# Stick-breaking attention: the values of the preceding step ahead of the transposes of a step on TensorE

## What was changed

In every step n the values of step n - 1 are issued on TensorE ahead of the transposes of step n, no longer behind them. In steps 5, 9 and 13, the second steps of a new pair, the two dense groups stand ahead of these values as before, and so ahead of the transposes as well. All instructions, buffers and semaphores stay as they were.

```diff
                     if n + 2 < SBN:
                         z_scores(n + 2)
-                    sb_transpose(n)
                     if n % TT == 1:
                         for c in SB_FIRST.get(n, ()):
                             first_gated(c)
                     if n >= 1:
                         sb_values(n - 1)
+                    sb_transpose(n)
                 first_gated(11)
                 sb_values(SBN - 1)
```

## What the kernel has to compute

```python
def stick_breaking_attention(q, k, v):
    for i in range(T // SB_QBLOCK):                     # 4 blocks of 128 queries
        q0, q1 = i * SB_QBLOCK, (i + 1) * SB_QBLOCK
        z = jnp.einsum('bqhd,bkhd->bhqk', q[:, q0:q1], k[:, :q1]).astype(jnp.float32) * scale
        strict = k_pos[None, :] < q_pos[:, None]
        log_1m = jnp.where(strict, -jax.nn.softplus(z), 0.0)
        later = lax.cumsum(log_1m, axis=3, reverse=True) - log_1m
        w = jnp.where(strict, jnp.exp(jax.nn.log_sigmoid(z) + later), 0.0)
        outs.append(jnp.einsum('bhqk,bkhd->bqhd', w.astype(v.dtype), v[:, :q1]))
```

## Baseline

| | |
|---|---|
| time, median of 3 runs | 2786.37 us (2785.5 to 2794.73) |
| profiled execution: time, span | 2781.1 us, 2779.3 us |
| TensorE clock granted, mean | 0.997 of full speed |
| TensorE busy | 2724.6 us, 98% of the span |
| VectorE, ScalarE, GpSimd busy | 44%, 45%, 42% |
| chain that ended last, TensorE's share | 85% |

### Its profile

The page is one execution under the profiler, slowest core; times in us unless marked ns, Lnnn a source line. Parts: engine busy times, 40 slices in busy tenths (PEclk is TensorE's granted clock), DMA queues, the critical chain, the costliest instruction groups (busy, mean ns, idle before and its releaser), DMA issues.

```text
span 2779.3 us, 42749 instructions
## 1 busy us (share of the span) xinstructions
PE 2724.6 (98%) x15918; PEld 2277.4 (82%) x15918; DVE 1217.1 (44%) x2066; ACT 1264.0 (45%) x1929; POOL 1168.9 (42%) x470
## 2 busy tenths in 40 slices
PE   8999999999999999999999999999999999999999
PEld 6876788888888776888888889998887678889987
DVE  6265214555123564125554057770315521367731
ACT  5356335555245465345554254452426543444442
POOL 3303554434444215553444544455432235454453
PEclk9999999999999999999999999999999999999999
DMA  6200333332334101342332333322431123322332
GB/s 180 88 13 13 81 112 106 91 106 91 106 111 117 46 13 35 102 133 76 98 98 91 125 87 99 106 95 96 137 101 46 50 61 102 122 91 92 105 106 84
DMA packets 331000, 250.77 MB, mean 90 GB/s; under 512 B 36774, under 2 KB 298614, under 8 KB 330870
## 3 DMA queue, kind: packets, MB, share of 16 engines
q1 hardware_dynamic: 328392, 247.63, 29.2%
q10 hardware_dynamic: 2478, 1.39, 0.2%
HBM read 246.52 MB, written 2.70 MB: 90 GB/s over the span
## 4 chain that ended last, share of the span: by engine, by line
PE 85%; DVE 4%; ACT 4%; issue 3%; DVEq 2%; POOL 1%; SPq 1%; ACTq 0%; DMA 0%; POOLq 0%
PE pair L2054 66%; PE pair L2472 9%; PE pair L2291 1%; PE pair L2329 1%; PE pair L2175 1%; PE pair L2347 1%; DVE wlo L1720 1%; POOL sB L634 1%; PE pair L2164 1%; POOL wlo L603 0%; PE pair L2398 0%; DVE x L1351 0%; PE pair L2415 0%; ACT whi L1057 0%; POOL wlo L619 0%
## 5 line engine op out<-in xcount | busy, mean ns | idle before, releaser
L596 POOL TENSOR_TENSOR wlo<-raw,whi 128x2048 fp32r<-128x2048 f32 x163 | 759.6, 4660 | 967.0 <-ACT whi L711 947.2
L2054 PE MATMUL pair<-hh,whi 128*128 128x512 f32 x1600 | 628.3, 393 | 2.5 <-issue 1.5
L2054 PE MATMUL pair<-hl,whi 128*128 128x512 f32 x1600 | 624.3, 390 | 0.0
L2054 PE MATMUL pair<-hh,wlo 128*128 128x512 f32 x1600 | 623.9, 390 | 0.0
L711 ACT ACTIVATE whi<-raw 128x2048 fp32r<-128x2048 f32 x167 | 319.7, 1914 | 437.5 <-PE pair L2054 425.8
L2054 PEld LDWEIGHTS pair<-hh,whi 128*128 128x128 f32 x1600 | 301.2, 188 | 70.8 <-issue 5.9
L2054 PEld LDWEIGHTS pair<-hh,wlo 128*128 128x128 f32 x1600 | 301.2, 188 | 63.5
L2054 PEld LDWEIGHTS pair<-hl,whi 128*128 128x128 f32 x1600 | 301.3, 188 | 61.1
L603 POOL TENSOR_TENSOR wlo<-raw,whi 128x256 fp32r<-128x256 f32 x128 | 100.8, 824 | 276.2 <-ACT whi L711 194.6
L2472 PE MATMUL pair<-hh,whi 128*128 128x256 f32 x576 | 166.4, 289 | 2.5 <-DVE tmp L1748 2.2
L2472 PE MATMUL pair<-hl,whi 128*128 128x256 f32 x576 | 162.9, 283 | 0.0
(11 more groups left out here) (408 smaller groups left out, 5500.4 us busy)
## 6 DMA issues: line engine op xcount, KB each, us to landing
raw<-in_w_in SPq DMA_DIRECT2D x118, 512.0 KB, 3.9
raw<-in_w_up SPq DMA_DIRECT2D x88, 512.0 KB, 4.5
raw<-in_ffn_w_gate SPq DMA_DIRECT2D x44, 512.0 KB, 3.9
raw<-in_ffn_w_up SPq DMA_DIRECT2D x44, 512.0 KB, 4.6
raw<-in_w_down SPq DMA_DIRECT2D x40, 512.0 KB, 4.0
raw<-in_ffn_w_down SPq DMA_DIRECT2D x40, 512.0 KB, 4.0
raw<-in_w_out SPq DMA_DIRECT2D x24, 512.0 KB, 4.2
raw<-in_w_proj_nsa SPq DMA_DIRECT2D x16, 256.0 KB, 4.0
```

The costliest lines, as they stand in the source:

```text
L596: pool.tensor_tensor(wlo[:, s, :], raw[:, s, :], whi[:, s, :].bitcast(f32), ALU.subtract).then_inc(lo_ready, 1)
L2054: o = pe.matmul(out, l, r, start=start and first, stop=stop and last)
```

## Forecast, written ahead of the run

TensorE was not the only limit: every fourth step a chain across engines must close. Losses of 1.2, about 0 and 1.5 us made +2.7 us in each of two layers, +5.5 us: 2792 us, range 2784 to 2798.

## Timing with the edit

Change in run time: +0.22%.

| | before | change |
|---|---|---|
| median | 2785.31 us (20 runs) | 2792.98 us (20 runs) |
| range of the runs | 2779.03 to 2794.73 us | 2784.83 to 2799.15 us |
| ratio | | 1.0022, 95% interval 1.0014 to 1.0030 |
| profiled execution: time, mean granted clock | 2781.1 us, 0.997 | 2799.15 us, 0.991 |

The change makes the kernel slower by 0.22%, 7.7 us between the medians. The two profiled executions lie further apart, 18 us, since that of before is one of its faster ones and that of the change its slowest. Most of those 18 us are granted clock (summed over stretches of 5 us, what the clock lacks of full speed comes to about 27 us after and 11 us before), and lie in part ahead of the first instruction that moved: the chain reaches the last scores ahead of the transposes of step 0 at 240.09 us before and at 245.64 us after.

The account below looks back on a forecast made before the run.

Parts of the forecast that it names:

- the three terms: Per layer of the stick-breaking stage: 1.2 us lost up to step 8's sigmoids, about 0 next round, 1.5 us at the end.
- the waits at the end: End of the stage: values of steps 13 and 14 wait for copies of their own transposes, 1.5 us with issue gaps.
- the round from step 8: Steps 8 to 12: copy and gate sigmoid delay in the same way what TensorE gains, net about 0.
- The transposes of step 4: Step 4: wide values of step 3 now stand ahead of these transposes, put 0.7 us later.
- The sigmoids of step 8: ScalarE after step 5: later copy, then weight conversion, delay the sigmoids opening the next chain to about 261.6, 1.2 us lost.
- a gain that the prediction names: Steps 8 and 12: small values of the step before, 0.44 us, move into TensorE's wait ahead of the transposes.
- Behind the stage nothing is absorbed: After the stage: TensorE is the limit for 55.32 us, so none of the loss is absorbed.
- The strongest way to end clearly slower: Round from step 8 loses 1.2 us too, end 1.8 us: 4.2 us a layer, 2795 us; slower given 0.18.

## Looking back

### Why the forecast of a small loss was right, and where its sum was not

The main cause of the loss is step 13, the second step of the last pair of heads in each layer. There the transposes of the weights were moved behind two groups of dense products and the widest values (the product of the weights of step 12 with the value matrix), and the values of step 13, which come straight behind these transposes, wait for ScalarE's copy of them: 0.90 us of idle TensorE, and 0.69 us more one step later. With the transposes of step 13 alone put back the kernel took 2783.99 us, ratio 1.0001 (0.9990 to 1.0012), against 1.0022 and, in a second set, 1.0027 for the change. With the two dense groups moved behind the transposes of steps 13 and 14 in place, the order otherwise that of the change, the ratio was 1.0002 (0.9989 to 1.0015).

The loss has two parts. One is the order itself: a line of time against mean granted clock, 2.16 us for each 0.001, puts the change 3.0 us above before at an equal clock. The other part, about 4.6 us by that line, is a lower mean clock, 0.9931 in 32 runs against 0.9953 in 65. The split is not sharp: in the chain of waits the order costs 0.8 us a layer, 1.6 us in all, which would leave some 6 us to the clock.

Each profile has two such stages, one a layer. In three of eight ends of stages that had the waits of 0.90 and 0.69 us the clock fell to the lower level, 1.2 GHz, behind them, and the values of step 14 took 0.98 to 1.05 us in place of 0.66; in eight ends without both waits it did not. The Trainium skill (TensorE: Matmul & The Clock Gate, Part 1) says that the gate lets the full rate through only while the engine was lately active. The three falls agree in kind, a fall to half the rate behind idle time; in the five other ends with the same waits no fall is seen. A fall behind other waits, of 0.61 and 0.83 us ahead of step 8, was seen once, in the kernel with steps 13 to 15 put back. The larger falls in the profiles lie elsewhere, above all at 890 to 975 us, in work that no kernel here changed, and in part at 95 to 170 us, ahead of the first instruction that moved. With the new order in steps 13 to 15 alone, which has the same waits at the end, the mean clock was 0.9958; it was low, 0.9928, with the order new from step 9 on, but on another chip. That the clock is lower with the change is measured twice, and that it is back at 0.9953 with step 13 put back once. By what way it comes to be lower away from the stage was not shown, and stays open.

Point by point:

- *Predicted 2792 us, a loss inside 0.3%; range 2784 to 2798.* Measured 2792.98, +0.22%. The direction came out, and for the reason given in one of the three terms, the waits at the end. That the size came out is luck: the forecast put all 5.5 us, 2.7 us a layer, on the order of the engines and nothing on the clock. The chain of waits gives 0.24 us for the first eight steps, -0.48 us for the round from step 8 and 1.05 us for the end, 0.8 us a layer or 1.6 us in all (3.0 us at an equal clock); the clock, which the forecast did not name, made up the rest.
- *The transposes of step 4 come 0.7 us later, held by the wide values of step 3.* Wrong: they came 0.18 us earlier. The scores ahead of them ran earlier, those of step 4 by 0.4 us (250.27 us after, less the 5.55 us by which its stage starts later, against 245.13 us before), and the wide values of step 3, whose copy came only 0.24 us later than before, filled the time in which TensorE had waited 0.90 us for GpSimd.
- *The sigmoids of step 8 start 1.2 us later, behind the copy of step 5 and the weight conversion.* The mechanism was there: copy 1.65 us later, conversion straight behind it, sigmoids straight behind that. The size was 0.25 us: the forecast had the copy 2.5 us later, and the difference is the step 4 that it put 0.7 us late and that came 0.18 us early. The 1.30 us that ScalarE had idle ahead of these sigmoids were in the forecast.
- *In the round from step 8, up to the transposes of step 12, gain and loss cancel.* It gained 0.48 us. ScalarE started the sigmoids of step 12 without the 1.94 us of idle time that it had ahead of them before, and the small values of step 7 stood in the wait for GpSimd.
- *The end loses 1.5 us in waits for copies.* Right: 1.42 us with steps 13 to 15 alone in the new order. In the change 1.05 us, as the small values of step 11 (0.37 us) move ahead of the transposes of step 12 into a wait, a gain that the prediction names but leaves out of its sum.
- *Behind the stage nothing is absorbed.* Right: behind the stage the chain is TensorE alone for 160.73 us, before and after. The 55.32 us of the forecast end where its window ended.
- *The strongest way to end clearly slower: the round from step 8 loses 1.2 us too, the end 1.8 us, 2795 us.* It did not happen: that round gained, and the end lost 1.05 us. What added to the loss was the clock.

### What to carry to other kernels

Putting work that is ready ahead of work that waits paid here while something else remained to cover the latency of the next consumer: the round from step 8 gained 0.48 us. In the last steps of the software pipeline, where no further scores follow, producing the transposes early mattered more than filling the wait ahead of them. Look at the drain of a loop by itself: one step put back there returned the whole loss, and so did two dense groups moved into the waits. Where executions of one kernel spread by 15 us, list the granted clock beside each time: with steps 13 to 15 alone in the new order a difference of 3 us showed at an equal clock with twelve runs, while the ratio, 1.0004 (0.9991 to 1.0017), could not tell it from nothing. Such a line is only as good as its slope. And a sum that hits the total should be held against the chain term by term: this one hit it with two of its three terms off and the clock left out.

### What the runs showed of the hardware beyond that

The kernel before, whose TensorE is busy for 98% of the span, ran at mean granted clocks between 0.992 and 0.998 from one execution to the next, and its times spread over 15 us (2777.86 to 2792.99 us in 65 runs); at 2.16 us for each 0.001 the clock accounts for some 13 of them. Reordering a few microseconds of instructions in two stages of 50 us went with a mean clock of the whole run lower by 0.002. Most of what the profiles of the change lack in clock lies hundreds of microseconds away from these stages, a part of it ahead of them.
